# Moving the gMLP branch's spatial product ahead of sparse attention, and its mask addition to GpSimd

## What was changed

The units of the second projection (`w_proj_b_2`) come ahead of those of the first. The spatial product moves from behind unit 15 to behind unit 10, into the PSUM banks 4 and 3 in place of 0 and 1. Its transposes, formerly all behind unit 17 into banks 2 and 3, are done in two halves behind units 11 and 12, both into bank 4, and their split into high and low parts moves with them. The first latent values now wait for `sp_out`, the first attention output for `yb_lo`. GpSimd adds the mask `selm` to `bias_t` behind each load of it, and VectorE's own addition of it goes; VectorE waits for `bm_ready`.

```diff
--- before.py
+++ after.py
@@ -77,7 +77,7 @@
 O_Q, O_KV, O_QI, O_KI, O_WI, O_U, O_V, O_GA, O_GB = (int(c) for c in np.cumsum((0, 512, 128, 512, 64, 8, 512, 512, 1024)))
 
 G2 = LAYERS * UNITS
-W_QI, W_K, W_Q, W_V, W_U, W_P1, W_P2, W_OUT, W_R = 0, 2, 3, 5, 8, 17, 19, 21, 25
+W_QI, W_K, W_Q, W_V, W_U, W_PB, W_PA, W_OUT, W_R = 0, 2, 3, 5, 8, 17, 19, 21, 25
 GELU_AT = (W_V, W_V + 1, W_U, W_U + 1)
 GATE_AT = (7, 10, 11, 12, 13, 14, 15, 16)
 TOP_AT = {5: (0, 0), 6: (0, 1), 7: (0, 2), 9: (1, 0), 10: (1, 1), 11: (1, 2)}
@@ -92,10 +92,9 @@
 GATHER_BANKS, FIRST_BANKS = (4, 7, 4, 7), (4, 7, 1, 2)
 FIRST = [(0, 0), (0, 1)] + [x for p in range(PAIRS - 1) for x in ((p + 1, 0), (p, 2), (p + 1, 1))] + [(PAIRS - 1, 2)]
 PLACES = 3
-YB_BANKS = (2, 3)
 PROJ_BANKS = ((5, 6), (7, 4))
 
-X_IX, X_QL, X_LNV, X_SP, X_S = 4, 8, 8, 15, 11
+X_IX, X_QL, X_LNV, X_SP, X_YB, X_S = 4, 8, 8, 10, 11, 11
 
 
 def raw_inc(u):
@@ -284,13 +283,13 @@
         lateT_done, lateT_c, ws_masked = [sem(x) for x in ("lateT_done", "lateT_c", "ws_masked")]
         UK_T, WS_T, KV_T = 1, 2, 3
         kv_normed, ql_done, ql_c = [sem(x) for x in ("kv_normed", "ql_done", "ql_c")]
-        ix_done, ix_rel, ix_sum, sel_ready = [sem(x) for x in ("ix_done", "ix_rel", "ix_sum", "sel_ready")]
+        ix_done, ix_rel, ix_sum, sel_ready, bm_ready = [sem(x) for x in ("ix_done", "ix_rel", "ix_sum", "sel_ready", "bm_ready")]
         gel_poly, gel_th, gel_out, lnv_stat, lnv_hat = [sem(x) for x in (
             "gel_poly", "gel_th", "gel_out", "lnv_stat", "lnv_hat")]
         sp_done, sp_out, ybT_done, yb_hi, yb_lo = [sem(x) for x in ("sp_done", "sp_out", "ybT_done", "yb_hi", "yb_lo")]
         s2_done, s2_max, s2_exp, s2_prob, t2_done, t2_c, v2_done, v2_c, a2_done, a2_hi, a2_lo = [sem(x) for x in (
             "s2_done", "s2_max", "s2_exp", "s2_prob", "t2_done", "t2_c", "v2_done", "v2_c", "a2_done", "a2_hi", "a2_lo")]
-        proj_1, proj_2, pm_hi, pm_lo = [sem(x) for x in ("proj_1", "proj_2", "pm_hi", "pm_lo")]
+        proj_b, proj_a, pm_hi, pm_lo = [sem(x) for x in ("proj_b", "proj_a", "pm_hi", "pm_lo")]
         rt_copied, rt_mm, rt_scaled, rt_in, rt_exp, comb_ready = [sem(x) for x in (
             "rt_copied", "rt_mm", "rt_scaled", "rt_in", "rt_exp", "comb_ready")]
         RT_BACK, RT_POS = 1, 2
@@ -375,7 +374,7 @@
             if u in (U_WO + 3, UNITS - 1):
                 return U_WO - 1
             if u == G2 + W_OUT + 3:
-                return G2 + W_P2 + 1
+                return G2 + W_PB + 1
             if u == G2 + W_R:
                 return u - 3
             return u - 3 if u in (U_FF, U_FF + 1, UNITS, UNITS + 1) else u - 2
@@ -460,7 +459,7 @@
                 if s >= 1:
                     pe.wait_ge(v2_c, s)
                 else:
-                    pe.wait_ge(ql_c, 4)
+                    pe.wait_ge(sp_out, TT)
                 for i in range(2):
                     for b in range(a + 1):
                         last = nc.tensor.matmul(ps[:, O_B, i * P:(i + 1) * P], ckv[:, b, :], pT[:, (2 * i + b) * P:(2 * i + b + 1) * P], start=b == 0, stop=b == a)
@@ -470,7 +469,7 @@
                 if s >= 1:
                     pe.wait_ge(a2_lo, s)
                 else:
-                    pe.wait_ge(ql_c, 4)
+                    pe.wait_ge(yb_lo, 2)
                 for i in range(2):
                     last = nc.tensor.matmul(ps[i * HD:(i + 1) * HD, TB, 0:P], w_uv[:, (2 * p + i) * HD:(2 * p + i + 1) * HD], o_lat[:, i, :], start=True, stop=True)
                 last.then_inc(a2_done, 1)
@@ -582,9 +581,9 @@
             col_of = {W_Q + j: O_Q + 256 * j for j in range(2)}
             col_of.update({w: o for w, o in zip(GELU_AT, (O_V, O_V + 256, O_U, O_U + 256))})
             col_of.update({w: O_GA + 256 * g for g, w in enumerate(GATE_AT)})
-            for w in range(W_Q, W_P1):
+            for w in range(W_Q, W_PB):
                 load2(w, w2[:, :, col_of[w]:col_of[w] + 256], KC, 256)
-            for w0, name in ((W_P1, "w_proj_a_2"), (W_P2, "w_proj_b_2")):
+            for w0, name in ((W_PB, "w_proj_b_2"), (W_PA, "w_proj_a_2")):
                 for j in range(2):
                     load2(w0 + j, t[name].rearrange("o (k p) n -> p (o k) n", p=P)[:, :, 512 * j:512 * (j + 1)], CC, 512)
             e_in = [t[n].rearrange("o e (p k) n -> p (o e) (k n)", p=P) for n in ("w_gate_2", "w_up_2", "w_down_2")]
@@ -603,7 +602,7 @@
             for k in range(4):
                 load2(W_OUT + k, t["w_out_2"].rearrange("o (k p) n -> p (o k) n", p=P)[:, 2 * k:2 * k + 2, :], 2, D)
             sp.wait_ge(ybT_done, 2)
-            sp.wait_ge(proj_2, 2)
+            sp.wait_ge(proj_a, 2)
             load_duo(2)
             load2(W_R, t["router_group_w_2"].rearrange("o (k p) n -> p (o k) n", p=P), KC, 36, 0, 4)
             load2(W_R, t["router_expert_w_2"].rearrange("o (k p) n -> p (o k) n", p=P), KC, 36, 4, 32)
@@ -689,6 +688,11 @@
             for s in range(8):
                 if s < 7:
                     bias_load(s + 1)
+                nk = P * (s // 4 + 1)
+                pool.wait_ge(bias_in[s % 2], 16 * (s // 2 + 1))
+                pool.wait_ge(sel_ready, s // 4 + 1)
+                b = bias_t[:, s % 2, :, 0:nk]
+                nc.gpsimd.tensor_tensor(b, b, bc(selm[:, s // 4, 0:nk], 1, 2), ALU.add).then_inc(bm_ready, 1)
 
             pool.wait_ge(ql_done, 4)
             pool.dma_start(lnb[:, 0, :], t["final_norm_g_2"].partition_broadcast(P)).then_inc(late_in, 16)
@@ -966,11 +970,11 @@
                         last = nc.scalar.activation(E2[:, s % 4, i, 0:nk], E2[:, s % 4, i, 0:nk], ACT.Exp, bias=nm2[:, s % 4, i:i + 1], accum_out=rs2[:, s % 4, i:i + 1])
                     last.then_inc(s2_exp, 1)
 
-            for w in range(W_P1):
+            for w in range(W_PB):
                 small(w, 0)
                 exponentials(w, 0)
                 small(w, 1)
-                if w < W_P1 - 1:
+                if w < W_PB - 1:
                     hi2(G2 + w + 2, W_COLS.get(w + 2, UCOLS))
                 exponentials(w, 1)
                 if w == X_LNV + 1:
@@ -1013,16 +1017,16 @@
                     act.wait_ge(lateT_done, KV_T)
                     nc.scalar.activation(ckvT, ps[:, TB, 0:T], ACT.Copy)
                     nc.scalar.activation(kiT, ps[:, TB, T:2 * T], ACT.Copy).then_inc(lateT_c, 1)
-            hi2(G2 + W_P1 + 1)
-            for w in range(W_P1, W_OUT):
+                if w in (X_YB, X_YB + 1):
+                    r = w - X_YB
+                    act.wait_ge(ybT_done, r + 1)
+                    nc.scalar.activation(br_hi[:, 1, 2 * r:2 * r + 2, :], ps[:, TB, :].rearrange("p (c t) -> p c t", c=2), ACT.Copy).then_inc(yb_hi, 1)
+            hi2(G2 + W_PB + 1)
+            for w in range(W_PB, W_OUT):
                 hi2(G2 + w + 2, W_COLS.get(w + 2, UCOLS))
-                if w == W_P1:
-                    for r in range(2):
-                        act.wait_ge(ybT_done, r + 1)
-                        nc.scalar.activation(br_hi[:, 1, 2 * r:2 * r + 2, :], ps[:, YB_BANKS[r], :].rearrange("p (c t) -> p c t", c=2), ACT.Copy).then_inc(yb_hi, 1)
-                if w >= W_P2:
-                    j = w - W_P2
-                    act.wait_ge(proj_2, j + 1)
+                if w >= W_PA:
+                    j = w - W_PA
+                    act.wait_ge(proj_a, j + 1)
                     nc.scalar.activation(xT_hi[:, 4 * j:4 * j + 4, :], gT[:, 4 * j:4 * j + 4, :], ACT.Copy, scale=0.5).then_inc(pm_hi, 1)
             for w in range(W_OUT, W_OUT + 3):
                 if w + 2 == W_R:
@@ -1470,15 +1474,13 @@
                     nk = P * (s // 4 + 1)
                     e = E2[:, s % 4, :, 0:nk]
                     dve.wait_ge(s2_done, s + 1)
-                    dve.wait_ge(bias_in[s % 2], 16 * (s // 2 + 1))
-                    dve.wait_ge(sel_ready, s // 4 + 1)
+                    dve.wait_ge(bm_ready, s + 1)
                     if s >= 4:
                         dve.wait_ge(t2_done, s - 3)
                     then(nc.vector.tensor_tensor(e, ps[:, s % 2, :].rearrange("p (i k) -> p i k", i=2)[:, :, 0:nk], bias_t[:, s % 2, :, 0:nk], ALU.add))
-                    then(nc.vector.tensor_tensor(e, e, bc(selm[:, s // 4, 0:nk], 1, 2), ALU.add))
                     nc.vector.tensor_reduce(nm2[:, s % 4, :], e, AX.X, ALU.max, negate=True).then_inc(s2_max, 1)
 
-            for w in range(W_P1):
+            for w in range(W_PB):
                 if w == W_K + 1:
                     dve.wait_ge(ev2, W_K + 1)
                     dve.wait_ge(late2_in, 9 * 16)
@@ -1523,32 +1525,33 @@
                 if w == X_SP:
                     for a in range(TT):
                         dve.wait_ge(sp_done, a + 1)
-                        last = nc.vector.tensor_tensor(vg[:, a, :], ps[:, a, :], lnv_g, ALU.mult)
+                        last = nc.vector.tensor_tensor(vg[:, a, :], ps[:, (TB, O_B)[a], :], lnv_g, ALU.mult)
                     then(last)
                     for a in range(TT):
```

(59 more changed lines are left out.)

## The computation

```python
# T = 256, D = 1024, 8 heads of 64, KV_RANK = 128, GMLP_WIDTH = 512
h = rms_norm_2(x, norm1_g[l])
proj = h @ w_in[l]
q, ckv, qi, ki, wi, u, v, ga, gb = jnp.split(proj, splits, axis=-1)
...
# sparse_attention: for each query the 64 keys with the largest index, then
scores = jnp.einsum('bqhr,bqkr->bqhk', ql, c_sel) * scale + bias
p = jax.nn.softmax(jnp.where(valid, scores, -jnp.inf), axis=-1)
o_lat = jnp.einsum('bqhk,bqkr->bqhr', p, c_sel)
...
o_a = jnp.einsum('bthr,rhd->bthd', o_lat, w_uv[l]).reshape(B, T, ATTN_WIDTH)
y_a = o_a @ w_proj_a[l]
# chunked_gmlp(u, v, ...):
u = jax.nn.gelu(u)
v = layer_norm_2(jax.nn.gelu(v), ln_g, ln_b)
s = jnp.einsum('gij,bcjge->bcige', tril(w_s), v) + b_s      # the spatial product
y_b = (u * s) @ w_proj_b[l]
merged = jax.nn.sigmoid(ga) * y_a + jax.nn.sigmoid(gb) * y_b
x = x + merged @ w_out[l]
h2 = rms_norm_2(x, norm2_g[l])
x = x + hier_moe(h2, ...)                                   # 32 experts, top 2
```

## The kernel as it stood

| | before |
|---|---|
| device time, median of 3 | 1363.06 us (1362.41 to 1365.6) |
| the profiled execution's time | 1362.41 us |
| its span in the trace | 1360.5 us |
| busy PE / PEld / DVE / ACT / POOL | 1287.3 / 1090.1 / 908.5 / 585.7 / 40.6 us |
| chain that ended last: PE / DVE / ACT | 63% / 25% / 5% |
| mask addition L1478 on DVE, 8 times | 4.5 us busy, 559 ns each |
| HBM read | 287.36 MB, 214 GB/s over the span |

### Profiler output for the unedited kernel

How to read it: one execution, slowest core, us unless ns; L and a number is a source line. 1 busy time by engine, 2 the same in 40 slices (tenths; PEclk the granted TensorE clock), 3 DMA queues, 4 the chain that set the end, 5 groups by cost and what they waited for, 6 DMA issues and landing times.

```text
span 1360.5 us, 21684 instructions
## 1 busy us (share of the span) xinstructions
PE 1287.3 (95%) x8713; PEld 1090.1 (80%) x8713; DVE 908.5 (67%) x1475; ACT 585.7 (43%) x911; POOL 40.6 (3%) x74
## 2 busy tenths in 40 slices
PE   7999999999999899999998999969989979999996
PEld 6999999778888799989987888859889966555553
DVE  3999877875555789997687655585787672223223
ACT  4345675444444434566644444444545442111111
POOL 1000000000000000000000000011000000001000
PEclk9999999999999899999998999989999989999999
DMA  9754434465555456443455555565445677999994
GB/s 297 244 188 155 155 94 155 156 217 185 187 188 195 140 186 203 154 155 101 132 202 183 186 187 185 187 179 177 135 139 194 231 277 275 419 420 421 421 420 190
DMA packets 172583, 289.70 MB, mean 213 GB/s; under 512 B 10389, under 2 KB 143141, under 8 KB 160205
## 3 DMA queue, kind: packets, MB, share of 16 engines
q1 hardware_dynamic: 169580, 281.55, 59.1%
q0 software_dynamic: 2752, 6.82, 1.8%
q10 hardware_dynamic: 160, 0.08, 0.0%
HBM read 287.36 MB, written 3.16 MB: 214 GB/s over the span
## 4 chain that ended last, share of the span: by engine, by line
PE 63%; DVE 25%; ACT 5%; issue 3%; DMA 3%; SPq 1%; DVEq 0%; ACTq 0%
PE ps L1797 10%; PE ps L1799 10%; PE ps L1798 10%; PE ps L1848 8%; DVE w_lo L1149 8%; PE ps L2294 7%; DVE cvh L1272 5%; PE ps L1850 4%; PE ps L2326 3%; ACT w_hi L730 3%; DMA raw<-in_w_up 2%; PE ps L2337 2%; DVE nm L1229 1%; DVE gT L1189 1%; DVE x_nat L1195 1%
## 5 line engine op out<-in xcount | busy, mean ns | idle before, releaser
L1149 DVE TENSOR_TENSOR w_lo<-raw,w_hi 128x2048 fp32r<-128x2048 f32 (+1 forms) x165 | 367.1, 2225 | 143.2 <-ACT w_hi L730 143.0
L730 ACT ACTIVATE w_hi<-raw 128x2048 fp32r<-128x2048 f32 (+1 forms) x165 | 307.4, 1863 | 227.8 <-PE ps L1799 213.0
L1797 PE MATMUL ps<-xT_both,w_lo 128*128 128x256 f32 x680 | 197.5, 290 | 0.1
L1799 PE MATMUL ps<-xT_both,w_hi 128*128 128x256 f32 x680 | 192.9, 284 | 0.0
L1798 PE MATMUL ps<-xT_both,w_hi 128*128 128x256 f32 x680 | 192.9, 284 | 0.0
L1848 PE MATMUL ps<-xT_both,w_hi 128*128 128x512 f32 x496 | 176.2, 400 | 0.0
L1797 PE MATMUL ps<-w_hi,xT_both 128*128 128x256 f32 (+2 forms) x536 | 162.0, 302 | 1.9 <-DVE w_lo L1149 1.6
L1798 PE MATMUL ps<-w_lo,xT_both 128*128 128x256 f32 (+2 forms) x536 | 159.2, 297 | 0.0
L1799 PE MATMUL ps<-w_hi,xT_both 128*128 128x256 f32 (+2 forms) x536 | 159.1, 297 | 0.0
L1797 PEld LDWEIGHTS ps<-xT_both,w_lo 128*128 128x128 f32 x680 | 130.9, 192 | 3.1 <-issue 2.5
L1798 PEld LDWEIGHTS ps<-xT_both,w_hi 128*128 128x128 f32 x680 | 130.9, 192 | 0.2
(11 more groups left out here) (412 smaller groups left out, 2244.3 us busy)
## 6 DMA issues: line engine op xcount, KB each, us to landing
raw<-in_w_in SPq DMA_DIRECT2D x72, 1024.0 KB, 5.1
raw<-in_w_ff SPq DMA_DIRECT2D x64, 1024.0 KB, 5.3
raw<-in_w_down SPq DMA_DIRECT2D x10, 1024.0 KB, 15.5
raw<-in_w_up SPq DMA_DIRECT2D x10, 1024.0 KB, 17.1
w_exp<-in_w_down SPq DMA_DIRECT2D x10, 1024.0 KB, 17.2
raw<-in_w_o SPq DMA_DIRECT2D x8, 1024.0 KB, 4.9
w_exp<-in_w_gate SPq DMA_DIRECT2D x8, 1024.0 KB, 16.4
raw<-in_w_gate SPq DMA_DIRECT2D x8, 1024.0 KB, 17.5
```

The costliest lines, as they stand in the source:

```text
L730: nc.scalar.activation(split_of(u)[0][:, 0:n], raw[:, u % RAW, 0:n], ACT.Copy).then_inc(hi_done, 1)
L1149: nc.vector.tensor_tensor(split_of(u)[1][:, 0:n], raw[:, u % RAW, 0:n], split_of(u)[0][:, 0:n].bitcast(F32), ALU.subtract).then_inc(split_ ...
L1797: nc.tensor.matmul(out_, left[1], right[0], start=start, stop=False)
L1799: return nc.tensor.matmul(out_, left[0], right[0], start=False, stop=stop)
```

## Forecast, written ahead of the run

TensorE sets the end where the change acts, with VectorE setting TensorE only at the start of the attention tasks; 1363.1 + 6.1 (waits) + 0.8 (clock) = 1370 us, range 1361 to 1377.

## On the chip

Run time went up by 0.56%.

| | before | after |
|---|---|---|
| device time, median of 5 | 1363.06 us | 1370.35 us (1369.94 to 1372.79) |
| ratio to before | | 1.0056, 95% interval 1.0041 to 1.007 |
| the profiled execution: time, span | 1362.41, 1360.5 us | 1369.89, 1368.1 us |
| busy PE / DVE / POOL | 1287.3 / 908.5 / 40.6 us | 1288.1 / 907.7 / 52.5 us |
| VectorE's mask addition | 4.5 us | none |

The account below looks back on a forecast made before the run.

Parts of the forecast that it names:

- TensorE would stand 4.7 us after unit 11, 2 us after unit 12 and 3.8 us inside unit 13: Start of the attention tasks: TensorE's waits on VectorE's product and its splits, 10.5 us in place of 4.35 us, +6.1 us.
- A second spell at the lower clock: Start of the attention tasks: another stretch at a lower granted clock may add 0.8 us, an estimate.
- GpSimd would take 1.3 us for 256 and 2.5 us for 512 elements of the mask addition: Attention tasks: durations of GpSimd's mask addition, scaled by width from its 128x288 product of 1.43 us.
- nothing would come back from its leaving VectorE: Attention tasks: the mask addition saved on VectorE, 0.42 to 0.7 us a task, is counted as no gain.
- the ring of load and addition on GpSimd: Attention tasks: GpSimd's mask addition stands behind a load issue, in the ring that each task waits for.
- The delay reaches the end in full: After the attention start: expert weights stream behind these gates, so the whole delay counts, 1363.1 + 6.1 + 0.8 = 1370.
- The strongest case for a faster kernel: Attention start: early product, short added waits, gaps of 4.35 us close, clock stays up (1.4 us): 1357.5 us; faster 0.13.

## Looking back

### Why the prediction was right in its cause and its size, and where it missed

The main cause of the loss: the spatial product's 3.9 us of VectorE work, and two waits for the splits of its result, were put into the one stretch of the block in which VectorE, not TensorE, sets the pace. TensorE's waits there rose from 4.35 us to 11.08 us. With two of the three VectorE passes left out, the first of them fell from 5.1 to 2.5 us and the time from 1370.35 to 1367.85 us; with the second half of the split moved ahead of a weight split in the queues of ScalarE and VectorE, the wait of 4.2 us went, and the time fell to 1366.29 us. (These and the next times were taken beside a kernel before of 1364.06 us, 1370.35 us beside one of 1363.06 us; differences between them are good to about 1 us.) With the mask addition put back on VectorE alone the kernel took 1370.23 us, and the kernel before with only the mask addition moved to GpSimd took 1363.51 us beside 1364.06 us: that part isn't the cause.

Point by point:

- *TensorE would stand 4.7 us after unit 11, 2 us after unit 12 and 3.8 us inside unit 13, for 4.35 us before.* Measured 5.12, 1.75 and 4.21 us: 11.08 for a forecast of 10.5 us. This came from following the order of each queue through the stretch, and was right place by place.
- *A second spell at the lower clock would add 0.8 us.* There was a second spell, behind the third wait, and it cost about 1.6 us by the starts of single products, twice the forecast. Both spells together lengthened TensorE's work by about 3.2 us in place of 1.5 us, 1.7 us more. The first lies between two waits on VectorE, as the one of before does, and there it only shortens the next wait: with the mask addition alone moved to GpSimd no such spell came in the profile, and TensorE's wait grew from 1.71 to 2.77 us in its place.
- *GpSimd would take 1.3 us for 256 and 2.5 us for 512 elements of the mask addition, and nothing would come back from its leaving VectorE.* The durations missed by almost a factor of two: alone they took 0.74 and 1.31 us. The row that I had scaled was a product of 288 columns with the gains, a different operation with other operands. That nothing comes back was right, but the reason given, the ring of load and addition on GpSimd, does not show: no wait of VectorE from 1000 to 1060 us ends with GpSimd. The additions made VectorE's softmax product longer instead, by 2.2 us over the first four tasks, where 1.7 us had been saved.
- *The delay reaches the end in full.* Nearly. Unit 17 starts 9.5 us later, the span ends 7.6 us later; 0.9 us are the transposes that formerly stood behind unit 17, and about 1 us came back around the start of the experts, where the granted clock was 0.92 in place of 0.89 over 45 us.
- *The strongest case for a faster kernel, 1357.5 us, was that the product comes early enough and the old waits close.* (Its own terms, 4.35 and 1.4 us off 1363.1 us, give 1357.3 us.) It would have needed free VectorE time ahead of the first softmax task. There VectorE worked without a gap from the key search on, and TensorE's waits rose to 11.08 us.

The waits and the clock alone give 8.4 us in the profile, and the time rose by 7.3 us: the misses on the clock and on the way to the end were of opposite sign, and this luck made the total of 1370 us look better than its terms.

Not tried alone: the order of the two projections, which the change turned round too. The wait ahead of unit 17 is 0.91 us in both traces, and behind that unit the changed kernel isn't longer, so it has no visible part in the loss.

### What to carry to other kernels

Before work is moved earlier, look for the engine that sets the pace at the place where it goes to, not on average: VectorE was busy for 67% of the span, but for 86% of the very 20 us into which the product went (1000 to 1020 us before the change), with no gap ahead of the first softmax task, and the 2.6 us that one run took out of there came back in full. Work that only has to be ready much later belongs behind that stretch. When a result passes from engine to engine, read what stands ahead of each step in that engine's own order; moving one small split ahead of a weight split gave back more than half of the loss here.

### What the runs showed of the hardware that I had not expected

GpSimd's addition and VectorE's operations with two inputs in SBUF keep each other out. The timeline of POOL after the change:

```profile
984.65 0.74 POOL L695 TENSOR_TENSOR wide<-wide,cvh 128x256 f32<-128x256 f32 x1 [57.59 <-DVE cvh L1442]
...
1014.31 1.76 POOL L695 TENSOR_TENSOR wide<-wide,cvh 128x256 f32<-128x256 f32 x1
...
1025.78 2.78 POOL L695 TENSOR_TENSOR wide<-wide,cvh 128x512 f32<-128x512 f32 x1
...
1034.14 1.31 POOL L695 TENSOR_TENSOR wide<-wide,cvh 128x512 f32<-128x512 f32 x1
...
1043.14 1.55 POOL L695 TENSOR_TENSOR wide<-wide,cvh 128x512 f32<-128x512 f32 x1 [0.15 <-DMA wide<-z_dram]
```

And DVE beside it, the softmax product at the first task, the weight split that covers the beginning of GpSimd's addition of 1014.31, and a bias addition:

```profile
1011.54 0.93 DVE L1452 TENSOR_TENSOR qkT<-qkT,rs 128x256 f32<-128x256 f32 x1
...
1013.18 2.28 DVE L1153 TENSOR_TENSOR w_lo<-raw,w_hi 128x2048 fp32r<-128x2048 f32 x1
...
1043.66 0.68 DVE L1480 TENSOR_TENSOR qkT<-ps,wide 128x512 f32<-128x512 f32 x1
```

Before the change the same softmax product reads:

```profile
1007.64 0.42 DVE L1448 TENSOR_TENSOR qkT<-qkT,rs 128x256 f32<-128x256 f32 x1
```

The addition takes 0.74 us for 256 elements and 1.31 us for 512 when it has the way free. The one that began at 1014.31 met VectorE's weight split, which ran from 1013.18 to 1015.46; it ended at 1016.07, 0.6 us after it. The softmax product takes 0.42 us in the kernel before; at 1011.54 it met an addition of GpSimd that ran from 1011.44 to 1012.19, and took 0.93 us; at 1027.55 it met the addition of 1025.78 to 1028.56, and took 1.29 us. VectorE's bias addition, which reads one of its inputs from PSUM, was not lengthened: at 1043.66, in the middle of an addition of GpSimd, it took 0.68 us for 512 elements, as at 1038.25 with none beside it. Where the starts lie well apart, whoever starts second waits for the other's end. The Trainium skill says this in "SBUF — State Buffer", section "Who interferes with whom": a VectorE instruction with two SBUF inputs contends with a GpSimd instruction that reads SBUF, the pair of ports that they share is an exclusive lock, and the order of issue decides who waits. In these rows the traces agree with it, in both directions.

When the two start almost together, the recorded starts, which are rough on POOL, do not tell who goes first. In the run with the second half of the split moved earlier, the weight split is recorded 0.15 us ahead of GpSimd's addition, and yet it was the one that waited: 3.58 us in place of 2.28 us, about one addition longer (DVE, then POOL):

```profile
1026.75 3.58 DVE L1157 TENSOR_TENSOR w_lo<-raw,w_hi 128x2048 fp32r<-128x2048 f32 x1 [0.30 <-ACT w_hi L734]
```

```profile
1026.90 1.28 POOL L695 TENSOR_TENSOR wide<-wide,cvh 128x512 f32<-128x512 f32 x1
```

So a short VectorE operation pays for the rest of a long GpSimd one, and this accounts for what taking four additions of 0.42 us off VectorE (1.7 us) bought, which is nothing: the four softmax products of the same tasks grew by 0.5, 0.35, 0.5 and 0.9 us, 2.2 us in all. This is a sum of rows; no run tests the lengthening alone.
